# Three weight transfers of a routed expert, begun at three points of the running expert

## The diff under test

`load` is split into three functions. In the loop over experts 4 to 63, the transfer of gate is begun when the slot is free, as before; that of up when the first half of the gate and up products of the running expert's first block is done; and that of down when the low part of that block's hidden values is ready. The running expert is e - 3, and its first block's index is loaded into a register of the sync engine. Experts 0 to 3 are loaded as before.

```diff
-            def load(e, i):
-                for cols, source in ((GATE, gate_k), (UP, up_k)):
-                    sp.dma_start(raw[i][:, cols].rearrange("p (j n) -> p j n", j=2),
-                                 source[bass.ds(e, 1)].rearrange("a p j n -> (a p) j n")).then_inc(s_weights_in[i], 16)
+            def load_gate(e, i):
+                sp.dma_start(raw[i][:, GATE].rearrange("p (j n) -> p j n", j=2), gate_k[bass.ds(e, 1)].rearrange("a p j n -> (a p) j n")).then_inc(s_weights_in[i], 16)
+
+            def load_up(e, i):
+                sp.dma_start(raw[i][:, UP].rearrange("p (j n) -> p j n", j=2), up_k[bass.ds(e, 1)].rearrange("a p j n -> (a p) j n")).then_inc(s_weights_in[i], 16)
+
+            def load_down(e, i):
                 sp.dma_start(raw[i][:, DOWN].rearrange("p (k n) -> p k n", k=2),
                              down_k[bass.ds(e, 1)].rearrange("a p k n -> (a p) k n")).then_inc(s_weights_in[i], 16)
+
+            def load(e, i):
+                load_gate(e, i)
+                load_up(e, i)
+                load_down(e, i)
...
             with sp.Fori(1, NE // 4) as quad:
                 for i in range(4):
-                    sp.wait_ge(s_w_free, quad * 4 + (i - 3))
-                    load(quad * 4 + i, i)
+                    e = quad * 4 + i
+                    first = sp.value_load(ints[0:1, bass.ds(e + (NE - 3), 1)], min_val=1, max_val=P)
+                    sp.wait_ge(s_w_free, e - 3)
+                    load_gate(e, i)
+                    sp.wait_ge(s_gu_full, first * 2 + 1)
+                    load_up(e, i)
+                    sp.wait_ge(s_hl_ready, first + 1)
+                    load_down(e, i)
```

## The program it belongs to

```python
def expert_block(args):
    tok, gt, e = args
    xb = jnp.take(xt, tok, axis=0, mode="fill", fill_value=0)
    hb = jax.nn.silu(xb @ w_gate[e]) * (xb @ w_up[e])
    return (hb @ w_down[e]) * gt[:, None].astype(xb.dtype)
...
routed = jax.ops.segment_sum(y.reshape(cap, D), buf_tok, num_segments=n_tok)
```

## Baseline

| | before |
|---|---|
| median of 3 runs | 2645.85 us |
| lowest, highest | 2634.79, 2647.76 us |
| the profiled execution | 2640.03 us |
| its span | 2638.2 us |
| PE busy over the span | 2307.5 us (87%) |
| DVE, ACT, POOL busy | 1474.6, 962.9, 594.7 us |
| weight transfers, 1 MB each | 64 gate, 64 up, 64 down |
| their median from issue to landing | 7.3, 9.4, 13.5 us |
| gather of tokens, issue to landing (90 between 1560 and 2520 us) | 2.9 / 7.2 / 10.7 us (least, median, most) |

### Its profile

How to read it: one execution, slowest core, us unless ns; L and a number is a source line. 1 busy time by engine, 2 the same in 40 slices (tenths; PEclk the granted TensorE clock), 3 DMA queues, 4 the chain that set the end, 5 groups by cost and what they waited for, 6 DMA issues and landing times.

```text
span 2638.2 us, 35466 instructions
## 1 busy us (share of the span) xinstructions
PE 2307.5 (87%) x12152; PEld 1682.0 (64%) x12153; DVE 1474.6 (56%) x2101; ACT 962.9 (36%) x1392; POOL 594.7 (23%) x598
## 2 busy tenths in 40 slices
PE   6979999977888877889987699999999999999991
PEld 2544444655666555624553488888898888888881
DVE  1159999766656534301462268656546665655655
ACT  2141122211111114300311367556546665655642
POOL 0000000012111110000007533333333333433343
PEclk8969999778778878999988799999999999999996
DMA  7010010000000001080251589888878888877964
GB/s 244 1 64 0 32 64 1 0 1 1 1 1 1 1 1 64 15 309 24 98 201 33 174 275 339 279 235 265 282 217 267 272 286 266 277 229 235 307 158 143
DMA packets 124048, 373.39 MB, mean 142 GB/s; under 512 B 18515, under 2 KB 24782, under 8 KB 123982
## 3 DMA queue, kind: packets, MB, share of 16 engines
q1 hardware_dynamic: 90462, 279.09, 28.0%
q0 software_dynamic: 32368, 89.24, 16.0%
q10 hardware_dynamic: 1152, 4.19, 0.4%
HBM read 321.28 MB, written 72.16 MB: 149 GB/s over the span
## 4 chain that ended last, share of the span: by engine, by line
PE 68%; DMA 14%; DVE 7%; issue 4%; ACT 3%; POOL 3%; ACTq 1%; PEldq 0%; SPq 0%; POOLq 0%; DVEq 0%; PEld 0%
PE psum L864 61%; DMA arena<-xn_tokens,idx_now 11%; PE psum L1224 4%; POOL dispatch L543 2%; DMA arena<-in_ada_w_dram 1%; ACT arena L598 1%; PE psum L1239 1%; DVE arena L1462 1%; DVE arena L1472 1%; PE psum L1106 1%; DVE arena L1705 1%; DVE arena L1455 0%; DMA arena<-in_w_out_dram 0%; ACT wh_d L598 0%; DVE arena L1464 0%
## 5 line engine op out<-in xcount | busy, mean ns | idle before, releaser
L864 PE MATMUL psum<-arena 128*128 128x128 f32 (+6 forms) x3728 | 1044.3, 438 | 72.8 <-ACT arena L598 31.1
L864 PEld LDWEIGHTS psum<-arena 128*128 128x128 f32 (+3 forms) x3728 | 581.5, 200 | 517.6 <-issue 399.9
L598 ACT ACTIVATE arena<-psum 128x512 f32<-128x512 f32 (+4 forms) x367 | 239.8, 654 | 738.7 <-PE psum L864 500.1
L1645 DVE TENSOR_TENSOR wl<-raw,wh 128x2048 fp32r<-128x2048 f32 x96 | 216.6, 2283 | 85.0 <-ACT wh L598 85.0
L1681 DVE SCALAR_TENSOR_TENSOR arena<-arena,psum 128x128 f32<-128x128 f32 x204 | 70.4, 346 | 272.2 <-ACT arena L832 271.2
L577 POOL DMA_INDIRECT moe_sum<-arena,idx_out x104 | 181.6, 1746 | 148.8 <-ACT arena L598 72.0
L864 PE MATMUL psum<-wl,xT_high 128*128 128x256 f32 x1632 | 212.3, 283 | 0.0
L864 PEld LDWEIGHTS psum<-wl,xT_high 128*128 128x128 f32 x1632 | 203.2, 192 | 0.0
L572 POOL TENSOR_TENSOR idx_out<-arena,idx_zero 128x1 int32<-128x1 int32 x104 | 94.1, 905 | 427.7 <-DMA moe_sum<-arena,idx_out 427.7
L598 ACT ACTIVATE wh<-raw 128x2048 fp32r<-128x2048 f32 x96 | 180.0, 1912 | 4.5 <-DMA moe_sum<-arena 4.5
L1391 DVE MAX8 m<-arena 128x8 f32<-128x384 f32 (+5 forms) x192 | 171.5, 893 | 5.7
(11 more groups left out here) (300 smaller groups left out, 2828.9 us busy)
## 6 DMA issues: line engine op xcount, KB each, us to landing
raw<-in_exp_w_gate_dram SPq DMA_DIRECT2D x64, 1024.0 KB, 7.3
raw<-in_exp_w_up_dram SPq DMA_DIRECT2D x64, 1024.0 KB, 9.4
raw<-in_exp_w_down_dram SPq DMA_DIRECT2D x64, 1024.0 KB, 13.5
arena<-in_ada_w_dram SPq DMA_DIRECT2D x12, 2048.0 KB, 8.6
arena<-in_w_in_dram SPq DMA_DIRECT2D x5, 2048.0 KB, 7.8
arena<-in_x_dram SPq DMA_DIRECT2D x16, 512.0 KB, 12.4
arena<-in_w_out_dram SPq DMA_DIRECT2D x2, 2048.0 KB, 10.8
x_rows<-arena SPq DMA_DIRECT2D x8, 512.0 KB, 12.0
```

The lines of the kernel that those rows point to most:

```text
L598: return act.activation(out_, in_, ACT.Copy, **kw)
L864: return pe.matmul(out_, lhsT, rhs, start=first, stop=last)
L1645: return tt(out_, x_, high.bitcast(F32), ALU.subtract)
```

## Measured

Run time went up by 0.88%.

Over 20 runs each, the changed kernel took 2658.86 us (2642.25 to 2692.47) and the kernel before 2636.97 us (2621.48 to 2652.3). The ratio is 1.0088, with a 95% interval of 1.0064 to 1.0112: about 22 us lost. The profiled execution of the changed kernel spans 2650.4 us.

The account below looks back on a forecast made before the run. TensorE was taken as the bound from about 1500 us on, so only its waits for data could change. The sum was 2645.9 - 10 + 6 = 2642 us, no change, with a range of 2621 to 2663 us.

Parts of the forecast that it names:

- TensorE bounds the stage: From about 1500 us on, TensorE is the bound: busy 193 of 200 us at clock 1.00, DMA share 0.82.
- The added waits and the register load of the sync engine are off the path: Sync queue, expert loop: two added waits and one register load are not on the path, so no cost was counted.
- The later weights cost nothing: Expert weights come up to 9 us later but start at least 20 us before ScalarE wants them; nothing added.
- Half of the 20.3 us of gather waits comes back: Gathers issued just before a new expert meet one transfer instead of three, mainly behind two-block experts: 10 us regained.
- 6 us are lost where down meets the gather of the first block: First block of an expert: down now meets the gather of the second block's tokens, losing 6 us.
- The strongest way to be slower: First blocks: up and down hit scatter and gather, some 40 gathers 0.7 us later, +28 us, 2674 us; slower by over 0.5%: 0.23.

## Review

### Why the prediction was wrong

The main cause of the measured outcome: in experts of two or more blocks, up and down are now moved at the moment when the tokens gathered by the first block should flow. TensorE's wait for those 28 gathers rose from 1.7 us to 23.4 us, in an expert stage that became 20.5 us longer; in a second pair of profiled executions it rose from 2.5 to 29.7 us and the stage by 35.9 us. All of the growth lies in these 28 experts, together 23.2 us longer (39.7 us in the second pair), while the 36 experts of one block became 2.8 us shorter (3.8 us). The whole kernel lost 22 us, from 2636.97 to 2658.86 us.

I had forecast 2642 us, no change, as the sum of 10 us regained and 6 us lost. Point by point:

- *TensorE bounds the stage.* Right: it was busy for 191.37 of 200 us after the change, at a granted clock of 1.00. That is why each microsecond of waiting is seen in the time.
- *The added waits and the register load of the sync engine are off the path.* Right: in both kernels gate is issued within half a microsecond of the end of the last matmul of an expert, all 60 times (for instance at 2013.73 behind a matmul begun at 2013.36 before, at 2015.89 behind one begun at 2015.51 after the change).
- *The later weights cost nothing.* Right: with the change ScalarE never waits for a weight transfer in the stage, and TensorE's waits for ScalarE's copies, between 1560 and 2520 us, fell from 17.9 to 13.1 us. It would not have held much further: with down begun only when the gather had landed, 13.4 us after gate by the median, ScalarE waited for weights for 22.6 us.
- *Half of the 20.3 us of gather waits comes back, 10 us, mainly behind experts of two blocks.* Wrong. Those gathers do meet fewer packets of weights (9 instead of 46) and land in 4.2 instead of 4.9 us, but nobody waited for them: the gathers issued in later blocks had 0.0 us of waits before. Of the 21.0 us of waits in the stage, 19.3 were for gathers issued in one-block experts, and there the change gave back 3.6 us. I had the sum of the waits, but not where they lay, which the same trace shows.
- *6 us are lost where down meets the gather of the first block.* This is the step that failed most: the mechanism was right and the term too small by a factor of nearly four; it measured 21.7 us. I had taken it that the burst of three transfers covered the scatter and the start of that gather "before as after", from the 13.5 us to landing of down, a median over all experts. In experts of two or more blocks the burst was done earlier. Averaged over 17 experts of two blocks before and 16 after, the 4 KB packets of weights and of scatter and gather that start in each microsecond after gate's issue are:

```
us after gate          4   5   6   7   8   9  10  11  12  13  14  15  16
before  weights       97 100 102 102 101  74  37  10   2   1   0   0   0
        scatter+gather 3   1   0   0   0   7  25  46  55  61  27   6   2
after   weights       65  57  59  72  94  70  22  10  42  66  61  52  22
        scatter+gather 7   2   0   0   0  13  33  44  29  24  39  31  17
```

  Before, the weights are through by microsecond 11, just as the scatter takes the engines, and the gather behind it has them, with the end of the scatter, to itself at 12 to 14. With the change the queue of weights runs at 57 to 72 packets from microsecond 4 to 7, where nothing else wants the engines, and the missing ones run at 12 to 16, beside the gather, which needs 8.4 instead of 7.0 us to land. Moving weights at 4 to 7 had delayed nobody, and that room was given up.
- *The strongest way to be slower: some 40 gathers come 0.7 us later, 28 us.* This is close to what came, but in fewer places: in the 28 experts of two or more blocks the gathers came 1.4 us later and 22 of them kept TensorE waiting, for 23.4 us; the gathers of one-block experts landed after 8.7 us by the mean, as before. I gave slower 0.23.
- The median of three runs that I started from, 2645.85 us, lay 9 us above that of twenty. With the measured terms in place of mine, 3.6 us back and 21.7 us lost, the same sum gives 2664 us from there, and 2655 us from the median of twenty, 4 us below the measured time. The sum had no term for TensorE's own busy time, which grew by 3.3 us, nor for its waits put down to "issue" (no releaser in the profile), which grew by 4.7 us, and it took the waits for ScalarE's copies as unchanged, which fell by 5.2 us in the stage; with these three it gives 2658 us.

The Trainium skill says on its page "DMA: Bandwidth & Descriptors", section "Issuing engines are not separate DMA queues", that transfers begun by the scalar, sync or gpsimd engine run on the same 16 DMA engines and interleave. The trace agrees: in one expert of two blocks the gather's packets started at up to 32 in a microsecond beside the scatter's last ones before the change, and at 16 to 24 beside 51 to 87 of weights, from another engine's queue, after it.

Which of the two late transfers does it? For the gathers issued in the first block of a longer expert, both. With down alone late (up begun with gate) TensorE waited for those gathers by 13.0 us, with up alone late by 5.4 us, with both by 23.4 us, against 1.7 us before; up to there the waits rise with the mean number of weight packets beside each gather, 168 before, then 186 with up alone, 287 with down alone and 393 with both. With both begun at the gather's issue, at two points instead of three, there were 414 packets and 20.8 us, so for these gathers the number of starts is not the cause.

In the kernel as a whole the late up weighs more. All waits for gathers in the stage were 21.0 us before, 34.1 with up alone late, 18.0 with down alone late and 39.1 with both; the kernels took 1.0077, 1.0040 and 1.0088 of the time before. A late down costs the longer experts 10.5 us, but makes the one-block experts 12.0 us shorter; a late up costs both, 8.3 and 5.2 us. With both at the gather's issue the longer experts lost 18.3 us, nearly as with the change, while the one-block experts won 9.8 us, and the ratio was 1.0030 (0.9988 to 1.0072). So up at its place 5 us behind gate is a part of the loss: without it the one-block experts win about as much as the longer ones lose. The lengths of the kernels with one transfer late, or both at the gather, are from one profiled execution each, and the changed kernel's own longer experts took 706.5 us in one and 722.0 us in another, so differences of a few microseconds between them show nothing.

What stays open: one-block experts react otherwise. The waits for their gathers were 19.3 and 17.3 us before and 15.7 and 14.6 with the change, but 28.7 us with up alone late, and 5.0 and 6.3 us in the two kernels in which down was begun at the gather's issue and no transfer 5 us after gate. Why up begun there costs them waits is not shown, and each of the last three is one profiled execution. And down alone late took 1.0040 (1.0001 to 1.0079) of the time before over ten runs, while the stage of its profile is 1.4 us shorter; that interval nearly reaches 1, and where those microseconds lie, if there are any, was not found. That clearing the gather's moment wins time was not shown either: in the kernel meant for it, which began down only when the gather had landed, the sync engine held up the next expert's transfers and the time was 1.0196 of that before.

### What to carry to other kernels

Spreading a burst is not smoothing in itself: ask at which microseconds of the period the DMA engines are free of transfers that someone waits for, and fill those first. In this kernel the long prefetch did best in the experts of several blocks when all of it began at once and was over before the awaited gather's data flowed; a start tied to an event of the compute engines easily falls on the very moment at which those engines order their own short, urgent transfer. A queue that issues in order passes the delay of one start on to all that follow. And sort waits by the kind of iteration before counting on a gain: a total of 20 us gives nothing back in iterations that had none.

### What the runs showed of the hardware

- While an accumulating scatter runs, the other queue all but stands still. The scatter's 4 KB packets are in the records for about 328 ns each against 159 ns for a plain one, and some 51 to 53 of them start per microsecond. In the stage of the kernel before, in microseconds in the midst of a weight transfer, 93 of its packets started by the mean where fewer than 10 packets of a scatter did, and 10 where 40 or more did. A scatter of 128 rows so takes some 2.5 us out of every block (an estimate: 128 packets at 51 per us).
- A gather's data start long after its issue, with the scatter ahead of it in its queue: in the kernel before, the gather issued at 2001.92 us moved its first packet at 2005.8, beside the last of the scatter's; in the same expert after the change, with down's packets there too, it was 5.4 us behind the issue instead of 3.9.
- TensorE's clock can fall behind a single long wait. In the stage it was granted at the level of 2.4 GHz but for 3.4 us at 1.2 GHz before the change and 10.2 us after it. These fell into one stretch before and three after, and each began within 2 us of the end of a wait of TensorE of 2.1 to 3.1 us (before: a wait up to 1852.3, the fall at 1853.8). Not every such wait had a fall behind it: one of 3.2 us up to 1665.7 had none. TensorE was busy for 3.3 us longer with the change, and for 12.2 us longer in the kernel that began down after the gather, with 30.7 us at 1.2 GHz.
